# A hybrid decoder step on eight cores: bias tables on 128 partitions, contiguous loads, one attention copy moved, key weights loaded from ScalarE

**Trace summary.** One profiled execution on the slowest core, in us unless ns is written; L12 is line 12 of the kernel. 1 busy time (PEld: TensorE's weight loads), 2 busy tenths in 40 slices (PEclk: granted clock), 3 DMA queues, 4 the chain that ended last, 5 costly groups with the idle time before them and its releaser, 6 DMA issues.

```text
span 534.4 us, 9276 instructions; the slowest of 8 cores (529.4 to 534.4 us)
## 1 busy us (share of the span) xinstructions
PE 512.3 (96%) x3776; PEld 481.1 (90%) x3776; DVE 305.2 (57%) x582; ACT 205.2 (38%) x338; POOL 176.3 (33%) x203
## 2 busy tenths in 40 slices
PE   8899999998999999999999999999999999999992
PEld 7699898987898899987887899999999999999991
DVE  2443203204212392276757598899999898656655
ACT  3441222002202311164446373645555555534423
POOL 0020000000000545243764176254565554443334
PEclk9999999998999999999999999999999999999997
DMA  7962203455310033055322345256655556656632
GB/s 176 271 180 80 80 1 85 58 79 136 120 40 0 1 121 120 4 176 160 119 89 80 91 160 180 94 192 190 210 174 182 189 170 190 168 162 182 182 101 80
DMA packets 26114, 67.79 MB, mean 127 GB/s; under 512 B 4188, under 2 KB 8504, under 8 KB 25944
## 3 DMA queue, kind: packets, MB, share of 16 engines
q1 hardware_dynamic: 26072, 67.20, 42.3%
HBM read 63.88 MB, written 3.44 MB: 126 GB/s over the span
## 4 chain that ended last, share of the span: by engine, by line
PE 77%; DMA 9%; DVE 8%; ACT 3%; SPq 1%; issue 1%; POOL 0%; ACTq 0%; DVEq 0%
PE psum L681 15%; PE psum L682 14%; PE psum L683 14%; DMA xraw<-in_xp 4%; PE psum L662 4%; PE psum L664 4%; PE psum L663 4%; PE psum L646 4%; PE psum L647 4%; PE psum L648 4%; PE psum L718 2%; DMA wkraw<-in_wK 2%; DMA raw<-in_wA 2%; DVE xgl L1526 1%; DVE dsq L1444 1%
## 5 line engine op out<-in xcount | busy, mean ns | idle before, releaser
L532 POOL TENSOR_TENSOR wlo<-raw,whi 128x256 fp32r<-128x256 f32 x149 | 142.7, 975 | 314.2 <-ACT whi L1025 314.1
L1025 ACT ACTIVATE whi<-raw 128x1024 fp32r<-128x1024 f32 (+1 forms) x90 | 93.4, 1041 | 101.9 <-DMA raw<-in_wF 38.4
L681 PE MATMUL psum<-xgh,whi 128*128 128x262 f32 x352 | 100.3, 285 | 0.2 <-DVE xgl L1526 0.2
L682 PE MATMUL psum<-xgl,whi 128*128 128x262 f32 x352 | 99.9, 284 | 0.0
L683 PE MATMUL psum<-xgh,wlo 128*128 128x262 f32 x352 | 99.7, 283 | 0.0
L1551 DVE TENSOR_TENSOR wlo<-raw,whi 128x768 fp32r<-128x768 f32 (+1 forms) x73 | 79.1, 1083 | 30.7 <-ACT whi L1025 29.9
L681 PEld LDWEIGHTS psum<-xgh,whi 128*128 128x128 f32 x352 | 66.4, 189 | 0.6 <-DVE xgl L1526 0.4
L682 PEld LDWEIGHTS psum<-xgl,whi 128*128 128x128 f32 x352 | 66.6, 189 | 0.0
L683 PEld LDWEIGHTS psum<-xgh,wlo 128*128 128x128 f32 x352 | 66.4, 189 | 0.0
L664 PE MATMUL psum<-wvh,xl 128*128 128x256 f32 x224 | 63.4, 283 | 0.0
L662 PE MATMUL psum<-wvh,xh 128*128 128x256 f32 x224 | 63.3, 283 | 0.0
(11 more groups left out here) (334 smaller groups left out, 1039.2 us busy)
## 6 DMA issues: line engine op xcount, KB each, us to landing
raw<-in_wF SPq DMA_DIRECT2D x44, 512.0 KB, 3.3
raw<-in_w SPq DMA_DIRECT2D x16, 512.0 KB, 3.6
raw<-in_wA SPq DMA_DIRECT2D x14, 512.0 KB, 4.2
xraw<-in_xp SPq DMA_DIRECT2D x27, 256.0 KB, 4.8
raw<-in_wO SPq DMA_DIRECT2D x8, 512.0 KB, 3.7
raw<-in_w SPq DMA_DIRECT2D x8, 384.0 KB, 3.2
wvraw<-in_wV SPq DMA_DIRECT2D x4, 520.0 KB, 12.3
xo_raw<-in_xo SPq DMA_DIRECT2D x1, 1552.0 KB, 8.8
```

What stands on the lines that cost most here:

```text
L532: ins = nc.gpsimd.tensor_tensor(wlo[:, s % RAW_SLOTS, part], raw[:, s % RAW_SLOTS, part], whi[:, s % HI_SLOTS, part].bitcast(F32), ALU.sub ...
L681: pe.matmul(out, a_hi, xhi[:, k], start=first, stop=False)
L682: pe.matmul(out, a_hi, xlo[:, k], start=False, stop=False)
L1025: copy = lambda dst, src, scale=1.0: nc.scalar.activation(dst, src, ACT.Copy, scale=scale)
```

**Starting point.**

| | us |
|---|---|
| median of 3 timed runs | 537.31 (536.84 to 538.14) |
| the profiled execution | 536.23 |
| span of its slowest core (7) | 534.4 |
| spans of all its cores | 529.4 to 534.4 |

**Task.**

```python
proj = x @ w_in                         # mLSTM q k v o, gates i f; attention q k v
h, C, n, m = mlstm_chunkwise(q, k, v, i_pre, f_pre, *state)
s = einsum(qb, kk) * SWA_HD ** -0.5 + rel_bias[t5_bucket(dist)]   # 32 buckets, 8 heads
s = where(valid, s, -1e30)              # 0 <= dist < 128
p = exp(s - mx) / (sum(exp(s - mx)) + exp(sink - mx))
mix = concat([h_ml, p @ vv])
x = layer_norm(ALPHA * x + mix @ w_out)
x = layer_norm(ALPHA * x + (silu(x @ w_gate) * (x @ w_up)) @ w_ffn_out)
```

**Change tried.** Four edits in one.

The table: the buckets get a 33rd row, which holds the mask, and relb a 33rd row of ones and 128 columns, each head's sixteen times. The one product gives all of the bias and mask, on 128 partitions; VectorE only copies it. Partition 16h + r writes eight of the 128 copies of head h.

The loads: tokens xp and the weights wK and wV are laid out in HBM by part, so that each load of a part reads one contiguous stretch. The sizes and the places in SBUF stay.

The attention: ScalarE's window_copy(0) stands ahead of window_exp(1), and VectorE's window_max(2) stands behind the copy of the decode values.

The key weights: ScalarE issues their five loads at its own beginning, ahead of its first rounding; SyncE's list loses them.

```diff
-        onehot, unseen, ext, relb = (early.sb("onehot", [32, HJ]), early.sb("unseen", [8, HJ]), early.sb("ext_sb", [8, HJ]), early.sb("relb", [32, 8]))
+        onehot, ext, relb = (early.sb("onehot", [33, HJ]), early.sb("ext_sb", [P, HJ]), early.sb("relb", [33, P]))
...
-                    sp.dma_start(xraw[:, n % 2, ks_], io["xp"][n, :, ks_]).then_inc(x_in[n % 2 * PARTS + p], 16)
+                    sp.dma_start(xraw[:, n % 2, ks_], io["xp"][n, p]).then_inc(x_in[n % 2 * PARTS + p], 16)
...
-                    sp.dma_start(kv_raw[i // PARTS][:, ks_], io["wV" if i // PARTS else "wK"][:, ks_]).then_inc(weights_in[i], 16)
+                    sp.dma_start(kv_raw[i // PARTS][:, ks_], io["wV" if i // PARTS else "wK"][i % PARTS]).then_inc(weights_in[i], 16)
...
-                sp.dma_start(xraw[:, 0, 0:1], io["xp"][0, :, 0:1]).then_inc(first_x_in, 16)
-                sp.dma_start(kv_raw[0][:, 0:1], io["wK"][:, 0:1]).then_inc(first_w_in, 16)
-                sp.dma_start(xraw[:, 0, 1:KP], io["xp"][0, :, 1:KP]).then_inc(x_in[0], 16)
-                sp.dma_start(kv_raw[0][:, 1:KP], io["wK"][:, 1:KP]).then_inc(weights_in[0], 16)
+                sp.dma_start(xraw[:, 0, 0:1], io["xp"][0, 0, :, 0:1]).then_inc(first_x_in, 16)
+                sp.dma_start(xraw[:, 0, 1:KP], io["xp"][0, 0, :, 1:KP]).then_inc(x_in[0], 16)
                 load_x(1, 0)
                 for p in range(1, PARTS):
                     load_x(0, p)
-                    load_kvw(p)
                     load_x(1, p)
...
                     if n == 4:
-                        sp.wait_ge(ext_ready, 2)
-                        sp.dma_start(io["ext"], ext[:].unsqueeze(1).broadcast_to([8, P, HJ])).then_inc(tables_out, 16)
+                        sp.wait_ge(ext_ready, 1)
+                        sp.dma_start(io["ext"].rearrange("h (r j) s -> (h r) j s", j=8),
+                                     ext[:].unsqueeze(1).broadcast_to([P, 8, HJ])).then_inc(tables_out, 16)
...
-                        pe.matmul(bank[7][0:8, 0:HJ], relb[:], onehot[:], start=True, stop=True).then_inc(ext_full, 1)
+                        pe.matmul(bank[7][:, 0:HJ], relb[:], onehot[:], start=True, stop=True).then_inc(ext_full, 1)
...
+                act.dma_start(kv_raw[0][:, 0:1], io["wK"][0, :, 0:1]).then_inc(first_w_in, 16)
+                act.dma_start(kv_raw[0][:, 1:KP], io["wK"][0, :, 1:KP]).then_inc(weights_in[0], 16)
+                for p in range(1, PARTS):
+                    ks_ = slice(p * KP, p * KP + KP)
+                    act.dma_start(kv_raw[0][:, ks_], io["wK"][p]).then_inc(weights_in[p], 16)
                 act.wait_ge(first_x_in, 16)
...
                 decays(2)
+                window_copy(0)
                 window_exp(1)
-                window_copy(0)
                 decays(3)
...
-                        nc.vector.tensor_copy(ext[:], bank[7][0:8, 0:HJ]).then_inc(ext_ready, 1)
-                        dve.wait_ge(ext_ready, 1)
-                        nc.vector.tensor_tensor(ext[:], ext[:], unseen[:], ALU.add).then_inc(ext_ready, 1)
+                        nc.vector.tensor_copy(ext[:], bank[7][:, 0:HJ]).then_inc(ext_ready, 1)
...
                 take(MV + 3)
-                window_max(2)
                 dve.wait_ge(slot_full, slot("decode_values"))
...
                 ins.then_inc(slot_taken, 1)
+                window_max(2)
                 take(MQ)
...
-        "wK": w[:, KVW:2 * KVW].reshape(KD, P, KVW).transpose(1, 0, 2),
+        "wK": w[:, KVW:2 * KVW].reshape(PARTS, KP, P, KVW).transpose(0, 2, 1, 3),
...
-            "xo": tiles(own), "xp": prefix.reshape(NB, BLOCK, KD, P).transpose(0, 3, 2, 1),
+            "xo": tiles(own), "xp": prefix.reshape(NB, BLOCK, PARTS, KP, P).transpose(0, 2, 4, 3, 1),
```

More of the change, by code:

```diff
@@ L444, in _ @@
                 late = ((ident, "c_ident"), (tri, "c_tri"), (causal, "c_causal"), (kct, "cache_kT"), (vc, "cache_v"))
-                for dst, src in ((relb, "rel_bias"), (onehot, "c_onehot"), (unseen, "c_unseen")):
+                for dst, src in ((relb, "rel_bias"), (onehot, "c_onehot")):
                     sp.dma_start(dst[:], io[src]).then_inc(ext_in, 16)
@@ L890, in _ @@
                         pe.wait_ge(k_taken, 4)
-                        pe.wait_ge(ext_in, 48)
-                        pe.matmul(bank[7][0:8, 0:HJ], relb[:], onehot[:], start=True, stop=True).then_inc(ext_full, 1)
+                        pe.wait_ge(ext_in, 32)
+                        pe.matmul(bank[7][:, 0:HJ], relb[:], onehot[:], start=True, stop=True).then_inc(ext_full, 1)
                     for t in range(2):
@@ L1594, in _ @@
                         dve.wait_ge(ext_full, 1)
-                        dve.wait_ge(ext_in, 48)
-                        nc.vector.tensor_copy(ext[:], bank[7][0:8, 0:HJ]).then_inc(ext_ready, 1)
-                        dve.wait_ge(ext_ready, 1)
-                        nc.vector.tensor_tensor(ext[:], ext[:], unseen[:], ALU.add).then_inc(ext_ready, 1)
+                        nc.vector.tensor_copy(ext[:], bank[7][:, 0:HJ]).then_inc(ext_ready, 1)
                     for t in range(2):
@@ L1831, in constants @@
         "c_ident": eye, "c_tri": (s < t), "c_causal": np.where(s <= t, 0.0, NEG),
-        "c_onehot": (np.arange(32)[:, None] == bucket) & seen,
-        "c_unseen": np.tile(np.where(seen, 0.0, NEG), (8, 1)),
+        "c_onehot": np.concatenate([(np.arange(32)[:, None] == bucket) & seen, np.where(seen, 0.0, NEG)[None]]),
     }
@@ L1854, in layout @@
     shared = {
-        "wK": w[:, KVW:2 * KVW].reshape(KD, P, KVW).transpose(1, 0, 2),
-        "wV": w[:, [*range(2 * KVW, 3 * KVW), *range(4 * KVW, base)]].reshape(KD, P, VGW).transpose(1, 0, 2),
+        "wK": w[:, KVW:2 * KVW].reshape(PARTS, KP, P, KVW).transpose(0, 2, 1, 3),
+        "wV": w[:, [*range(2 * KVW, 3 * KVW), *range(4 * KVW, base)]].reshape(PARTS, KP, P, VGW).transpose(0, 2, 1, 3),
         "wG": w[:, 4 * KVW:base].reshape(KD, P, 8).transpose(1, 0, 2),
@@ L1863, in layout @@
         "b_gates": np.concatenate([f("b_igate")[0], f("b_fgate")[0]]).reshape(1, 8),
-        "rel_bias": f("rel_bias"), "sinks": sinks[heads].reshape(1, 8),
+        "rel_bias": np.concatenate([np.repeat(f("rel_bias"), P // 8, axis=1), np.ones((1, P))]), "sinks": sinks[heads].reshape(1, 8),
         "sink_col": np.broadcast_to(sinks.reshape(2, 1, J), (2, DT, J)).reshape(32, 1),
```

**Forecast.** TensorE, busy 96%, was taken as the bound, leaving its waits and lower clock to win back. Core 6, made slowest at 530.65 us by the terms, cuts the span by 3.75 us: 536.23 to 532.5 us, range 529.0 to 536.4.

**After the run.** Run time went down by 0.85%.

The changed kernel takes 531.94 us (median of six runs, five of them at 531.53 to 532.49), the kernel before 536.79 us in the six runs beside them. The ratio is 0.9915, 95% interval [0.9889, 0.9941]: 0.85% faster. The forecast was 532.5 us, range 529.0 to 536.4.

A forecast was written before the change was run, and what follows sets the result against it.

The forecast's parts named there:

- The table write: Writing the table from 128 partitions removes TensorE's wait on xl: 3.9 us on core 7 with the clock, 1.5 on core 6.
- the fast bound: The table write at the 322 GB/s of the last stores, taking 5 us.
- the 16 us bound: The table write on sixteen engines at the present rate of each, 98 GB/s, taking 16 us.
- The rival of a write bound by its HBM side: Table write stays slow, the wait on xl stays, core 7 wins only 0.65 + 0.3: 535.3 us; chance 0.04.
- The attention: Reordered copies end the waits on ptw and decode values; after a new wait, net 0.65 us on core 7, 0.05 on core 6.
- The new wait: TensorE waits 0.65 us at the second value tokens, as the third window's maxima come later.
- The start: Contiguous pieces and key weights issued by ScalarE: gain 0.3 us, between a gain of 2.5 and a loss of 4.7.
- Rival 1: The start is fed faster and the key weights' waits go: 530.3 us, or 529 if the first product starts earlier; chance 0.30.
- Rival 2: In the start the queues alternate at unchanged rate and tokens come late: core 6 loses 4.7 us, 537.5 us; chance 0.18.
- full loss: In the start, the third quarter of block 0 begins 4.7 us later because its tokens land late.

The follow-up runs named there:

- the table alone: The kernel before with only the table's edit (128 partitions, no mask addition): 534.06 us, ratio 0.9964.
- the step-4 table: The changed kernel with the table on 8 partitions four apart (0, 4, 8 to 28): 533.37 us in one execution.
- both finds: The changed kernel with SyncE issuing the key weights in order of use and the third window's maxima ahead of the decode values: 531.80 and 531.07 us, no ratio.
- again: The changed kernel itself, unaltered, timed again beside the next runs: 532.09 us, ratio 0.993.
- without the maxima: The changed kernel with VectorE's third-window maxima back ahead of the decode values, ScalarE's copy still moved: 531.97 us, ratio 0.9926.

**Why the prediction was right, and where it was not.**

**The total** came out (532.5 forecast, 531.94 measured), and so did its largest term. In part this is luck. Core 7 was to win 4.85 us and won 4.7, but its start won 0.85 where 0.3 was put down, and the edit of the attention nothing where 0.65 was. Core 6 was to become the slowest, 1.85 us earlier; it ends 3.3 us earlier, as its start won 1.5 us, and core 7 stays the slowest. The sizes of the start were off, and two of its rivals turned out to be true at once.

The forecast took the profiled execution and not the median as its base, which would have given 533.6, because stalls of a single core make the runs differ. The clocks of the executions bear that out. Half the clock from 127.6 to 131.0 us takes some 0.003 off a core's mean. The slowest core has a mean of 0.990 or less in 32 of 42 executions of the kernel before (those beside the experiments), in 3 of 8 with the table alone and in none of 10 of the changed kernel.

**The table write: right, with half of its reason.** The whole stall went on every core, and with it the lower clock of core 7, the only one that had it. The bounds of the write were 16 us (sixteen engines at the rate of each) and 5 us (the rate of the stores); it took 4.5 us, at 373 GB/s in its middle, faster than the fast bound. I read the DMA share of 0.46 as half of the engines being at work. That was so, but these engines were themselves four times slower than they could be (49 against 200 GB/s). The table on 16 partitions lands on the 16 us bound almost exactly (97 GB/s; 98 was reckoned), and eight partitions four apart show that neighbours were in each other's way. The rival of a write bound by its HBM side is refuted. From first value product to end core 7 wins 3.9 us, the size of this term, but with the 0.56 us of the attention distance in it and about as much given back to waits on GpSimd's wlo (0.5 to 1.0 us) and VectorE's x.

**The worth of one part alone: too high.** By the terms of the sum the table alone takes core 7 to 530.5 us and leaves core 6 the slowest at 531.0, 3.4 us off the span. It brought 0.36%, 1.9 us. What the sum didn't carry is that the start differs from run to run and core to core: by 4.2 us in one profile of the table alone, by 4.5 us in that of the step-4 table. The time is that of the worst, and in both profiles the worst has a fall of the clock around the end of its wait. The prediction counted the lower clock at the stall, where it measured 1.4 us, and not in the start.

**The attention: the mechanism right, the gain on core 7 not the edit's.** The new wait was put at 0.65 us at the second value tokens and measures 0.72. The net gain was put at 0.65 us on core 7 and 0.05 on core 6. On core 6 the distance stays at 42.48 us. On core 7 it falls by 0.56 us, but it does so with the table alone as well, where the wait on ptw is 0.5 us with the old order and not 1.1. So the edit as a whole measures nothing on any core, and the 0.6 us more that core 7 waited on ptw weren't the order's; what caused them stays open. With the maxima back in their old place the distance is 0.6 us shorter on all cores: the diff's two moves work against each other, and in this stretch the second gives back what the first won. What it costs in the time isn't shown, as the run without it took as long.

**The start: the term was too small.** 0.3 us was put down as the gain. Core 7 won 0.85 us (33.42 to 32.57, near the forecast of 33), core 6 won 1.5 us (33.31 to 31.81). In the mean of the eight cores it was 0.6 us. That small number is the difference of two larger ones, and the runs separate them. The mean time of the first value product:

| | one queue | two queues |
|---|---|---|
| strided | 32.5 (before), 32.6 (table alone) | 33.8 |
| contiguous | 30.6, 30.4 (both finds, second run) | 31.9, 31.7 (again), 31.6 (without the maxima) |

Contiguous pieces win about 2 us with either way of issuing, and the second queue loses about 1.2 us with either layout. Of the loss with strided pieces some 0.5 us is the clock's, by an estimate from its falls above: three cores at 1.4 us each, over eight. Rival 1 (fed faster; the product near 30) is what contiguous pieces do by themselves: 30.1 and 30.4 on cores 6 and 7 with one queue, and 529.7 us, where 530.3 or 529 had been worked out. Rival 2 (the tokens come late) is what the second queue does by itself: with strided pieces 535.54 us, against 534.06 with one queue (the table alone). Its full loss of 4.7 us didn't come, since it was reckoned at an unchanged rate and the rate had risen. The forecast's reason, that the two pull against each other, holds; taking them for about equal was a guess, and the layout is the stronger.

**On what was weighed beside it.** The issuing engine doesn't add bandwidth once the pieces are contiguous: 310 GB/s from one queue, 305 from two. This agrees with the rule cited from the Trainium skill (DMA: Bandwidth & Descriptors, Issuing engines are not separate DMA queues). With strided pieces the mean with two queues was higher (274 against 238 and 244), but the ranges of the cores overlap (237 to 318 against 206 to 299).

**What to carry to other kernels.**

A second queue for loads that share full DMA engines bought no bandwidth here once the pieces were contiguous, and it cost the order: leave loads that are used in turn on one queue, in the order of use. Lay the pieces out in HBM so that each transfer is one contiguous run, and spread the SBUF side of a transfer over all partitions; eight neighbouring partitions cost a factor of 7.6 here. When one core's stall is taken away, look for what sets the next slowest core before the gain is summed: here almost half of it went to the scatter of the start. And look at the granted clock around the end of a long wait of TensorE: where it fell, the wait cost 1.4 to 1.7 us more than its length.

**What was not expected of the hardware.**

- **Neighbouring partitions.** A packet of 1536 B out of SBUF took 232 ns when about eight engines (by the DMA share) read partitions 0 to 7, 231 ns when sixteen read 0 to 15, 65 ns when eight read 0, 4, 8 to 28, and 68 ns when sixteen read all 128.
- **Contiguous pieces of the same packets.** In the start of core 7 the tokens' packets are 2048 B in both layouts and their median is 84 ns in both. The mean falls from 158 to 113 ns (108 with one queue): both layouts have slow packets among many of usual speed, the strided one more of them (19% take over twice the median, against 8%). The trace doesn't say what slows them.
- **Turns between queues.** With two queues the landings on core 7 alternate almost load by load: tokens 6.42, weights 7.00, tokens 7.82, weights 8.04, tokens 9.63, weights 10.38 us.
- **The clock around a long wait.** In ten profiles of a core the granted clock fell to 0.50 well ahead of the kernel's end, each time around the end of a wait of TensorE of 1.9 to 3.5 us: on xl, on the key weights or on x. Not every such wait was followed by it: core 6 before waited 2.5 us on the key weights at a full clock.
